# An SSD layer on one core: first weight chunk and x loaded in halves, constants by need, position softmax spread out, last state updates behind the second norm

## The chip, the core and the metric

The kernel runs on one core of one Trainium2 chip, in one launch, all in fp32. The metric is device time in microseconds (us); the figure of a kernel is the median of its runs. The core has five engines with their own instruction streams, which meet only at semaphores: TensorE (PE; its weight loads are listed as PEld), VectorE (DVE), ScalarE (ACT), GpSimd (POOL) and SyncE (SP), which here does nothing but start DMA transfers. ACT and POOL start a few transfers too. SP's transfers run on the queue listed as q1, ACT's on the one listed as q10.

## What is computed

One step of a two-layer decoder trunk on 256 prompt tokens and 8 sample tokens (264 columns, D = 1024). Layer 0 is a Mamba-2 SSD mixer, layer 1 a sparse attention; each is followed by a mixture of 16 experts. The change lies wholly in the SSD mixer, which the reference computes so (cut):

```
proj = h @ w_in                                  # z (2048), xbc (3072), dt (32)
conv = silu(conv_b + sum_k xpad[:, k:k+t] * conv_w[k])      # 4 taps over xbc
dt   = softplus(dt_raw + dt_bias);  cum = cumsum(dt * a_heads)
y    = einsum(cb * decay, x * dt) + (C . state) * exp(cum)
new_state = state * exp(cum_end) + einsum(x * dt * to_end, B)
y    = (y + d_skip * x) * silu(z)
y    = y * rsqrt(mean(y*y over a group of 512) + 1e-5) * norm_g     # 4 groups
out  = y @ w_out
```

For the 8 sample tokens the state (8 x 32 heads x 64 x 128, 1 MB a token) is read, decayed, updated and written out again. Apart from this, `pos_w` goes through a softmax over 64 positions, whose result only layer 1 uses, and the output `win_old` is a plain copy of `cache_win[:, 1:]`, 8 MB from DRAM to DRAM.

## The kernel before

**Order of the work.** Everything is written out by hand: each engine has one list of instructions for the SSD stage, and the waits on semaphores in it fix the order. Features lie on the 128 partitions and the 264 tokens along the free axis. `w_in` comes in ten chunks of 2 MB (`load_wk`, L239; each 128 x 4096, that is 8 k-slices of 512 columns) through three slots `wk[0..2]`; a chunk holds four output tiles, and a tile is 8 matmuls, which the trace shows as 16 records. PE first does the 32 columns of dt (L619, operand `wdt`), then tiles m = 1..24 of xbc (`conv_tile`, L487 to L496), then z between the head pairs.

**The start.** SP loads all of x, `wdt`, chunk 0, then 15 constants on one semaphore `ld_const` (L264 to L269), `pos_w` and the page table, chunks 1 and 2, `hsel`. DVE's list begins with the softmax of `pos_w` (L754 to L759, with one exponential by ACT at L408 in the middle). Behind it ACT takes dt from the first bank (L412) and works out softplus and decay (L412 to L418). Only then does ACT take conv tiles out of PSUM (L424, L425), DVE does the four taps (`conv`, L688 to L702) and ACT the silu (L381). After tile 5 PE turns dt by a transpose (`turn_dt`), DVE copies that out behind conv(6) (L772, L773), and after tile 7 PE needs the copy for the running sums (`cumulate`, from L520).

**The pairs.** For 16 pairs of heads PE makes a z tile and the y of a pair; ACT the decays (L449 to L453), the scaling of the sample states by `scale_state` (L391) and `take_z` (L385); DVE the weights (L725), `read_state` (L739), `y_out` (L729) and `add_state(t)` (L749), four instructions for each t = 4 b + g of token b and group g. How many `add_state` lie in which pair is said by `new_by` (L210): up to t = 20 by pair 13, t = 21 to 23 in pair 14, 24 to 26 in pair 15, 27 behind the pairs.

**States, and the buffers that they share.** State b lies in buffer `std[b % 4]`. `store_state(b)` waits until all four groups of b are updated, and writes it out (L246). The eight 1 MB parts of `w_out` go into slots that come free late; the last part shares its slot with states 2 and 6:

```
w_at = [ring[:, 1, 0:2048]] + [...] + [ring[:, 1, 2048:CH]]
std = [..., ring[:, 1, o + 2048: ...] for o in (0, 2 * CH)]       # std[2] is w_at[7]
```

So SP's list (L312 to L326) has, one behind the other:

```
store_state(5)
load_b(sp, 7)
store_state(6)
sp.wait_ge(st_out[2], 32)         # state 6 has landed in DRAM
load_w(7)                         # w_out rows 1792 to 2047, k = 14 and 15
sp.wait_ge(st_done, NG)
load_unit(sp, 0, 4, ring[:, 1, CH:2 * CH])
... store ssm_prompt, store_state(7), load_unit 5, then units 1, 2, 0 and 3
```

**The end of the stage.** Sample gating (L830), squares (ACT L468), `mean_square` by PE (L591), roots by ACT (L405), the four `normalize(g)` by DVE (L836, L838). PE makes `state(g)` (L599) in between and then the output projection `out_part(m, g)` (L609): groups 0 to 2 of six output tiles, `mean_square(3)`, group 3 of the same six (its first tile waits for `w_out` part by part, `ld_w[k // 2]`), then tiles 6 and 7. ACT, after it has copied the last prompt state out (L475), starts the copy `win_old` on its own queue (L478). When PE has read the slots, SP loads the first expert weights (L110), and layer 0's mixture of experts begins; further units are loaded as PE frees slots.

Of the kernel before, what the change touches and what calls it, by code (L numbers as in the profile page):

```python
# [16 lines left out]
ALU = mybir.AluOpType  # L17
ACT = mybir.ActivationFunctionType
AX = mybir.AxisListType
# [39 lines left out]
def trunk(nc, I, O):  # L59
    root = ExitStack()  # L60
    with root:
# [86 lines left out]
        with ExitStack() as ssd:  # L148
            def sb(name, shape, dt=F32):
# [60 lines left out]
            new_by = [min(2 * i, 16) if i < 9 else 16 + i - 8 if i < 14 else 21 + 3 * (i - 13) for i in range(NPAIR)]  # L210

            (ld_x, ld_dt, ld_pos, ld_hsel, pos_d, pos_a, pads, dt_abs, dt_ready, da_ready, conv_done, silu_done, conv_out,
# [4 lines left out]
                    "ld_x", "ld_dt", "ld_pos", "ld_hsel", "pos_d", "pos_a", "pads", "dt_abs", "dt_ready", "da_ready", "conv_done", "silu_done", "conv_out",  # L217
# [17 lines left out]
            with nc.Block() as block:  # L235
                @block.sync
                def _(sp):
                    def load_wk(c):
                        sp.dma_start(wk[c % 3], I["ssd_w_in"][wk_src[c]]).then_inc(ld_wk[c % 3], 16)  # L239
# [24 lines left out]
                    for dst, name in ((convp, "conv_params"), (taps[:, :, 0:3, :], "conv_state"),  # L264
                                      (ident[:], "ident"), (ones[:], "ones"), (m384[:], "m384"), (lnp[:], "lnp"),
                                      (rw[:], "router_w"), (rbias[:], "router_bias"),
                                      (epst[:], "eps"), (iota64[:], "slot_numbers"), (lower4[:], "lower4"), (heads[:], "heads"), (normg[:], "norm_g"),
                                      (iotaT[:], "token_numbers"), (tokid[:], "token_ids")):
# [107 lines left out]
                def _(act):  # L376
                    A = nc.scalar.activation

                    def silu(m):
                        act.wait_ge(conv_done, m)  # L380
                        A(cv[:, conv_at[m - 1], :], cacc[:, m % 2, :], ACT.Silu).then_inc(silu_done, 1)  # L381
# [55 lines left out]
                    silu(JC)  # L437
                    take_z(0)
# [44 lines left out]
                def _(pe):  # L483
# [3 lines left out]
                    def conv_tile(m):  # L487
                        c, s = (m - 1) // 4, ((m - 1) // 4) % 3
                        if m % 4 == 1:
# [4 lines left out]
                        for k in range(KD):  # L494
                            last = mm(pt[m % 4][:, 0:T], wc[:, k, ((m - 1) % 4) * P:((m - 1) % 4 + 1) * P], xT[:, k, :], start=k == 0, stop=k == KD - 1)  # L495
                        last.then_inc(tile_done, 1)  # L496
# [12 lines left out]
                    def turn_dt():  # L509
                        pe.wait_ge(dt_ready, 1)  # L510
                        for q in range(QT):
# [104 lines left out]
                    pe.wait_ge(ld_x, 16)  # L616
                    pe.wait_ge(ld_dt, 16)
# [67 lines left out]
                def _(dve):  # L685
# [67 lines left out]
                    dve.wait_ge(ld_pos, 32)  # L753
                    dve_step(dve, V.tensor_reduce(wst[:], wb[:], AX.X, ALU.max))  # L754
                    V.tensor_tensor(wb[:], wb[:], wst[:].unsqueeze(2).to_broadcast([P, 4, BLK]), ALU.subtract).then_inc(pos_d, 1)
# [3 lines left out]
                    V.tensor_tensor(wb[:], wb[:], wst[:].unsqueeze(2).to_broadcast([P, 4, BLK]), ALU.mult)  # L759
                    dve.wait_ge(ld_const, 16 * 15)  # L760
# [7 lines left out]
                    for m in range(1, NT):  # L768
                        conv(m)
                        if m == 6:  # L770
                            dve.wait_ge(tr_done, 1)
                            V.tensor_copy(dtt[:], aux[:, 0:2 * NH].rearrange("p (q h) -> p q h", q=QT))  # L772
                            V.tensor_copy(dtat[:], aux[:, 2 * NH:4 * NH].rearrange("p (q h) -> p q h", q=QT).unsqueeze(2).to_broadcast([P, QT, 2, NH])).then_inc(tr_taken, 1)  # L773
                        elif m == 8:
# [5 lines left out]
                        elif m == 11:  # L780
# [3 lines left out]
                            V.tensor_tensor(bcp[:], cv[:, JX:JX + NG, SEQ:T], cv[:, JX + NG:JC, SEQ:T], ALU.mult).then_inc(bc_pe, 1)  # L784
                        elif m == 13:
# [26 lines left out]
                    for i in range(NPAIR):  # L812
# [16 lines left out]
                    dve.wait_ge(z_silu, 2)  # L829
                    V.tensor_tensor(c3, c3, zs[:, :, SEQ:T], ALU.mult).then_inc(s_gated, 1)  # L830
# [1329 lines left out]
```

## Time and profile before

| | us |
|---|---|
| median of 3 runs | 1167.97 (1164.39 to 1169.42) |
| the profiled execution: time | 1171.1 |
| its span (first to last instruction) | 1169.3 |
| PE busy in it | 1051.3 (90%) |
| DVE, ACT, POOL busy | 469.3, 297.0, 133.3 |
| SSD stage: last output tile of PE ends | 299.6 |

Times in rows are us from the span's start unless marked ns. A busy time is the union of an engine's instructions; a row with xN merges N instructions of the same line. "[3.9 <-ACT z L385]" is idle time ahead of the row and what ended it. The ends of matmuls are modelled. The granted clock of PE is given as a share of its full 2.4 GHz: 1.00, or 0.50 (1.2 GHz), or a mean of the two over a stretch.

### The profile page before, as it was taken

What the parts mean: (1) busy time and instruction counts of PE and PEld (TensorE: products, weight loads), DVE (VectorE), ACT (ScalarE), POOL (GpSimd) and SP (SyncE); (2) the same over time, 40 slices, a digit from 0 to 9 for tenths busy, and PEclk for the clock granted to TensorE, in tenths of its full rate; (3) what the DMA queues carried; (4) which work ended last, traced back from release to release, by engine and by line L of the source; (5) the groups of instructions that cost most, each with busy time, mean ns of one, the idle gap of its engine ahead of it and who ended that gap; (6) DMA issues with size and microseconds to landing.
All of it is one profiled execution on the core that took longest, in us unless ns stands there. A gap on an engine that the chain in (4) does not pass through costs nothing. (4 is left out here: it accounts for less than half of the span.)

```text
span 1169.3 us, 14744 instructions
## 1 busy us (share of the span) xinstructions
PE 1051.3 (90%) x5243; PEld 658.4 (56%) x5243; DVE 469.3 (40%) x1383; ACT 297.0 (25%) x765; POOL 133.3 (11%) x121
## 2 busy tenths in 40 slices
PE   7899998698799999899799989779989999989868
PEld 5688775587554444344477875345755344444347
DVE  2769898932331112011355977472161111111132
ACT  2211798700321111111220015362051011101031
POOL 0000013300001000000004724452000000000000
PEclk9899998799988999999999998889988999999989
DMA  8744696675959999999556975949368899999901
GB/s 287 248 163 149 220 278 215 198 281 198 399 225 408 427 429 428 425 427 428 213 216 235 339 262 178 370 136 382 128 265 370 363 427 426 428 428 426 417 4 38
DMA packets 88943, 347.36 MB, mean 297 GB/s; under 512 B 14690, under 2 KB 52578, under 8 KB 72322
## 3 DMA queue, kind: packets, MB, share of 16 engines
q1 hardware_dynamic: 81186, 313.57, 69.3%
q10 hardware_dynamic: 5376, 24.40, 5.3%
q0 software_dynamic: 2304, 8.39, 1.8%
q8 instruction: 45, 0.74, 0.3%
q14 instruction: 32, 0.26, 0.1%
HBM read 331.66 MB, written 23.04 MB: 303 GB/s over the span
## 5 line engine op out<-in xcount | busy, mean ns | idle before, releaser
L1097 PE MATMUL mh<-expert_ring,x_packed 128*64 128x512 f32 x768 | 173.0, 606 | 14.6 <-DMA expert_ring<-in_moe_w_up 12.7
L1349 DVE TENSOR_TENSOR hid<-mh,silu_gate 128x512 f32<-128x512 f32 x16 | 11.1, 692 | 374.8 <-PE mh L1097 325.9
L1097 PEld LDWEIGHTS mh<-expert_ring,x_packed 128*64 128x64 f32 x768 | 58.2, 140 | 126.3 <-issue 124.3
L1119 PE MATMUL mo<-expert_ring,hid_T 128*64 128x512 f32 x384 | 89.1, 618 | 1.4 <-ACT hid_T L1218 1.4
L495 PE MATMUL ss<-xT,expert_ring 128*128 128x264 f32 x384 | 90.0, 395 | 0.0
L1563 PE MATMUL na<-xT,expert_ring 128*128 128x264 f32 (+1 forms) x336 | 78.8, 398 | 6.1 <-DMA expert_ring<-in_nsa_w_in 3.3
L495 PEld LDWEIGHTS ss<-xT,expert_ring 128*128 128x128 f32 x384 | 73.8, 195 | 13.8 <-issue 0.8
L1563 PEld LDWEIGHTS na<-xT,expert_ring 128*128 128x128 f32 (+1 forms) x336 | 64.6, 193 | 20.2 <-DMA expert_ring<-in_nsa_w_in 4.1
L506 PE MATMUL ss<-xT,expert_ring 128*128 128x264 f32 x256 | 64.1, 406 | 6.1 <-ACT z L385 6.1
L1179 PE MATMUL mg<-acc,expert_ring 128*128 128x264 f32 x256 | 61.7, 406 | 7.2 <-ACT acc L883 7.2
L1097 PE MATMUL mh<-expert_ring_more,x_packed 128*64 128x512 f32 x256 | 58.3, 609 | 7.7 <-DMA expert_ring_more<-in_moe_w_up 3.6
L1252 POOL DMA_INDIRECT x_rows_packed<-x_rows,slot_token_int x16 | 15.6, 973 | 430.6 <-DVE slot_token_int L1312 219.2
L609 PE MATMUL ss<-conv_out,expert_ring 128*128 128x264 f32 x256 | 59.2, 394 | 4.9 <-DVE conv_out L838 4.2
L1179 PEld LDWEIGHTS mg<-acc,expert_ring 128*128 128x128 f32 x256 | 51.4, 202 | 17.5 <-issue 8.0
L506 PEld LDWEIGHTS ss<-xT,expert_ring 128*128 128x128 f32 x256 | 49.3, 198 | 19.5 <-ACT z L385 9.3
L1119 PEld LDWEIGHTS mo<-expert_ring,hid_T 128*64 128x64 f32 x384 | 27.4, 142 | 55.0 <-issue 51.2
L609 PEld LDWEIGHTS ss<-conv_out,expert_ring 128*128 128x128 f32 x256 | 49.7, 195 | 14.2 <-DVE conv_out L838 4.6
L1218 ACT ACTIVATE hid_T<-mo 128x512 f32<-128x512 f32 x16 | 9.6, 599 | 171.8 <-PE mo L1106 171.8
L1097 PEld LDWEIGHTS mh<-expert_ring_more,x_packed 128*64 128x64 f32 x256 | 20.1, 140 | 44.3 <-issue 41.9
L1227 ACT ACTIVATE y_slots<-mo 128x512 f32<-128x512 f32 x32 | 17.4, 595 | 108.8 <-PE mo L1119 108.8
L1130 PE MATMUL mo<-scatter_gates,y_slots 128*128 128x264 f32 x128 | 40.6, 399 | 2.4 <-ACT y_slots L1227 2.4
L126 POOL TENSOR_TENSOR expert_ring<-expert_ring,pos_softmax 128x1024 f32<-128x1024 f32 x14 | 39.4, 2839 | 20.6 <-DMA expert_ring<-in_cmp_pages 20.6
(377 smaller groups left out, 1541.1 us busy)
## 6 DMA issues: line engine op xcount, KB each, us to landing
expert_ring<-in_moe_w_down SPq DMA_DIRECT2D x24, 2048.0 KB, 22.3
expert_ring<-in_moe_w_gate SPq DMA_DIRECT2D x24, 2048.0 KB, 17.2
expert_ring<-in_moe_w_up SPq DMA_DIRECT2D x24, 2048.0 KB, 23.5
expert_ring<-in_ssd_w_in SPq DMA_DIRECT2D x10, 2048.0 KB, 7.9
expert_ring_more<-in_moe_w_gate SPq DMA_DIRECT2D x8, 2048.0 KB, 14.7
expert_ring_more<-in_moe_w_up SPq DMA_DIRECT2D x8, 2048.0 KB, 19.2
expert_ring_more<-in_moe_w_down SPq DMA_DIRECT2D x8, 2048.0 KB, 22.5
expert_ring<-in_cmp_pages SPq DMA_DIRECT2D x40, 256.0 KB, 4.5
```

The costliest lines, as they stand in the source:

```text
L126: return eng.tensor_tensor(x, x, wb[:, a:a + 1, :].unsqueeze(1).to_broadcast([P, NPG, 2, BLK]), ALU.mult)
L495: last = mm(pt[m % 4][:, 0:T], wc[:, k, ((m - 1) % 4) * P:((m - 1) % 4 + 1) * P], xT[:, k, :], start=k == 0, stop=k == KD - 1)
L506: last = mm(z_bank[:, 0:T], wc[:, k, (j % 4) * P:(j % 4 + 1) * P], xT[:, k, :], start=k == 0, stop=k == KD - 1)
L609: last = mm(o_bank[m][:, 0:T], w_at[k // 2][:, (k % 2) * D + m * P:(k % 2) * D + (m + 1) * P], cv[:, k, :], start=k == 0, stop=k == JX - 1)
L1097: last = mm(hb[w][s * CAP:(s + 1) * CAP, :], xg[:, k, s * CAP:(s + 1) * CAP], unit(6 * i + 2 * w + s)[:, k * FF:(k + 1) * FF], start=k == ...
L1119: last = mm(ob[2 + a][s * CAP:(s + 1) * CAP, :], ht[:, k, s * CAP:(s + 1) * CAP], unit(6 * i + 4 + s)[:, o:o + 512], start=k == 0, stop=k ...
L1130: mm(sc_bank[d % 4][:, 0:T], ys[:, d * P:(d + 1) * P], sgt[:, i, :], start=True, stop=True).then_inc(sc_done, 1)
L1179: last = mm(gb[m % 2][:, 0:T], wc[:, k, (m % 4) * P:(m % 4 + 1) * P], acc[:, k, :], start=k == 0, stop=k == KD - 1)
L1227: A_(ys[:, a * 512:(a + 1) * 512], ob[2 + a][:], ACT.Copy).then_inc(ys_ok, 1)
L1252: nc.gpsimd.indirect_dma_start(xrow[:, i % 2, :], None, x_rows[L][:, :], bass.IndirectOffsetOnAxis(idxi[:, i:i + 1], 0)).then_inc(row[i % ...
L1349: V.tensor_tensor(hid[:], hb[1][:], sg[:], ALU.mult).then_inc(hid_ok, 1)
L1563: last = mm(pb[m % 8][0:M, 0:T], wc[:, k, (m % 4) * P:(m % 4) * P + M], xT[:, k, :], start=k == 0, stop=k == KD - 1)
```

## The change

Five edits, all in the SSD stage. x and chunk 0 come in halves, in the order x half 1, chunk half 1, x half 2, `wdt`, chunk half 2; PE does the first four k-slices of tiles 1 to 3 ahead of dt, and the other four behind it. Four constants (`heads`, `ones`, `conv_params`, `conv_state`) get a semaphore of their own, `ld_first`; the other eleven follow chunk 1, and `pos_w` and the page table follow chunk 2. The softmax is cut up: maximum and subtraction go to DVE's place m = 12, the exponential to ACT behind the last silu, sum, reciprocal and product to the end of DVE's list ahead of the output tiles. `new_by` ends at 21, so `add_state(21)` to `add_state(27)` run behind `normalize(1)`, and `normalize(3)` runs ahead of `add_state(28)` to `(31)`. The gating of the sample rows (L830) moves up behind the last weights.

```diff
-            new_by = [min(2 * i, 16) if i < 9 else 16 + i - 8 if i < 14 else 21 + 3 * (i - 13) for i in range(NPAIR)]
+            new_by = [min(2 * i, 16) if i < 9 else min(16 + i - 8, 21) for i in range(NPAIR)]
 SP:
-                    sp.dma_start(xT[:], I["xT"].rearrange("(k p) t -> p k t", p=P)).then_inc(ld_x, 16)
+                    sp.dma_start(xT[:, 0:4, :], x_src[:, 0:4, :]).then_inc(ld_x, 16)
+                    sp.dma_start(wk[0][:, 0:2048], I["ssd_w_in"][wk_src[0]][:, 0:2048]).then_inc(ld_half, 16)
+                    sp.dma_start(xT[:, 4:8, :], x_src[:, 4:8, :]).then_inc(ld_x2, 16)
                     sp.dma_start(wdt.rearrange("p k n -> p (k n)"), I["ssd_w_dt"]).then_inc(ld_dt, 16)
-                    load_wk(0)
-                    for dst, name in ((convp, "conv_params"), (taps[:, :, 0:3, :], "conv_state"),
+                    sp.dma_start(wk[0][:, 2048:CH], I["ssd_w_in"][wk_src[0]][:, 2048:CH]).then_inc(ld_wk[0], 16)
+                    for dst, name in ((heads[:], "heads"), (ones[:], "ones"), (convp, "conv_params"), (taps[:, :, 0:3, :], "conv_state")):
+                        sp.dma_start(dst, I[name]).then_inc(ld_first, 16)
+                    load_wk(1)
 ...                     (the other eleven constants, on ld_const)
+                    load_wk(2)
                     sp.dma_start(wb[:], I["pos_w"]).then_inc(ld_pos, 16)
                     sp.dma_start(ptab[:], I["page_table"]).then_inc(ld_pos, 16)
-                    load_wk(1)
-                    load_wk(2)
 ACT:
-                    act.wait_ge(pos_d, 1)
-                    A(wb[:], wb[:], ACT.Exp).then_inc(pos_a, 1)
-                    act.wait_ge(ld_const, 16 * 15)
+                    act.wait_ge(ld_first, 64)
 ...
                     silu(JC)
+                    act.wait_ge(pos_d, 1)
+                    A(wb[:], wb[:], ACT.Exp).then_inc(pos_a, 1)
                     take_z(0)
 PE:
                     pe.wait_ge(ld_x, 16)
+                    pe.wait_ge(ld_half, 16)
+                    for m in range(1, 4):
+                        conv_tile(m, range(4))
+                    pe.wait_ge(ld_x2, 16)
                     pe.wait_ge(ld_dt, 16)
 ...                     (dt, as before)
                     for m in range(1, NT):
-                        conv_tile(m)
+                        conv_tile(m, range(4, KD) if m < 4 else range(KD))
 ...                     (turn_dt, and DVE behind m = 6, wait for ld_const, 16 * 11)
 DVE:
-                    dve.wait_ge(ld_pos, 32)
-                    dve_step(dve, V.tensor_reduce(wst[:], wb[:], AX.X, ALU.max))
-                    V.tensor_tensor(wb[:], wb[:], ... ALU.subtract).then_inc(pos_d, 1)
-                    dve.wait_ge(pos_a, 1)
-                    dve_step(dve, V.tensor_reduce(wst[:], wb[:], AX.X, ALU.add))
-                    dve_step(dve, V.reciprocal(wst[:], wst[:]))
-                    V.tensor_tensor(wb[:], wb[:], ... ALU.mult)
-                    dve.wait_ge(ld_const, 16 * 15)
+                    dve.wait_ge(ld_first, 64)
 ...                     (at m == 12: wait for ld_pos, maximum, subtraction)
                         weights(2 * i + 1)
+                        if i == NPAIR - 1:
+                            dve.wait_ge(z_silu, 2)
+                            V.tensor_tensor(c3, c3, zs[:, :, SEQ:T], ALU.mult).then_inc(s_gated, 1)
 ...
-                    dve.wait_ge(z_silu, 2)
-                    V.tensor_tensor(c3, c3, zs[:, :, SEQ:T], ALU.mult).then_inc(s_gated, 1)
                     y_out(JX - 1)
 ...
                     dve.wait_ge(s_sum, 1)
-                    add_state(27)
                     normalize(0)
                     normalize(1)
+                    for t in range(21, 28):
+                        add_state(t)
                     normalize(2)
+                    normalize(3)
                     for t in range(28, NPC):
                         add_state(t)
-                    normalize(3)
+                    dve.wait_ge(pos_a, 1)
+ ...                    (sum, reciprocal, product of the softmax)
```

SP's list behind `hsel`, ACT's list behind the pairs with the start of `win_old`, and PE's order behind dt stay as they were.

## Rows read from the trace of the kernel before

**Rows 1.** Busy time by stretch: length, engines' busy us, granted clock, DMA share, GB/s.

```profile
30.00:48.00 18.00, 13.70 (x57) 10.97 (x57) 14.10 (x53) 3.48 (x13) 0.00 (x0) 0.81 0.77 245
...
350.00:420.00 70.00, 68.24 (x333) 32.00 (x331) 11.93 (x31) 8.47 (x16) 4.85 (x5) 0.95 1.00 420
```

**Rows 2.** Chronological view, 0 to 30 us: start, us, engine, line, what, idle before it.

```profile
6.52 5.41 PE L619 MATMUL ss<-xT,b_tok 128*32 128x264 f32 x16 [6.52 <-DMA b_tok<-in_ssd_w_dt]
11.86 18.35 PE L495 MATMUL ss<-xT,expert_ring 128*128 128x264 f32 x80
...
20.98 0.46 ACT L412 ACTIVATE dt<-ss,head_params 32x264 f32<-32x264 f32 x1
...
26.29 0.17 DVE L694 COPY last_prompt<-decay 128x3 f32<-128x3 f32 x1 [0.60 <-ACT weights_sbm L425]
```

**Rows 3.** Chronological view of PE: running sums, tiles behind them, two later z tiles.

```profile
42.19 0.64 PE L520 MATMUL ss<-dta_tok,m 128*128 128x32 f32 x2 [4.30 <-DVE dta_tok L773]
...
45.94 11.70 PE L495 MATMUL ss<-xT,expert_ring 128*128 128x264 f32 x48
...
134.16 3.83 PE L506 MATMUL ss<-xT,expert_ring 128*128 128x264 f32 x16 [1.02 <-ACT z L385]
...
181.37 6.81 PE L506 MATMUL ss<-xT,expert_ring 128*128 128x264 f32 x16 [3.93 <-ACT z L385]
```

**Rows 4.** Waits of DVE, 28 to 122 us: total us, times, longest.

```profile
DVE last_prompt L694 <- ACT weights_sbm L425: 18.8, 9, 6.4
```

**Rows 5.** Chronological view of ACT, 120 to 124 us.

```profile
122.67 1.28 ACT L440 ACT_TABLE_LOAD   x1
```

**Rows 6.** Chronological view of DVE, 218 to 245 us.

```profile
218.51 1.03 DVE L725 TENSOR_TENSOR weights_sbm<-decay,cb_masked 128x384 f32<-128x384 f32 x2 [0.49 <-ACT decay L453]
...
222.99 0.29 DVE L830 TENSOR_TENSOR conv_out<-conv_out,z 128x128 f32<-128x128 f32 x1
...
240.34 4.28 DVE L749 SCALAR_TENSOR_TENSOR expert_ring<-b_spread,dt_x_dec,expert_ring 128x128 f32<-128x128 f32 x16
```

**Rows 7.** Chronological view of ACT, 218 to 224 us.

```profile
218.74 2.44 ACT L391 ACTIVATE expert_ring<-expert_ring,expanded 128x128 f32<-128x128 f32 x8
223.31 0.31 ACT L468 ACTIVATE z<-conv_out 128x128 f32<-128x128 f32 x1 [2.13 <-DVE conv_out L830]
```

**Rows 8.** Chronological view of PE, the output projection.

```profile
235.81 32.28 PE L609 MATMUL ss<-conv_out,expert_ring 128*128 128x264 f32 x144 [0.73 <-issue]
...
272.69 26.87 PE L609 MATMUL ss<-conv_out,expert_ring 128*128 128x264 f32 x112 [4.15 <-DVE conv_out L838]
```

**Rows 9.** Chronological view of the issues by ACT and SP, 227 to 284 us.

```profile
227.94 0.39 SPq L246 DMA_DIRECT2D out_ssm_sample<-expert_ring  x1
233.03 0.33 SPq L259 DMA_DIRECT2D expert_ring<-in_ssd_w_out  x1
...
235.12 0.86 ACTq L478 DMA_DIRECT2D out_win_old<-in_cache_win  x1
...
244.64 39.01 SPq L246 DMA_DIRECT2D out_ssm_sample<-expert_ring  x1
```

**Rows 10.** DMA issues, 225 to 235 us: count, KB each, us from issue to landing.

```profile
expert_ring<-in_ssd_w_out SPq DMA_DIRECT2D x1, 1024.0 KB, 5.1
```

**Rows 11.** DMA issues, 235 to 245 us, same columns.

```profile
out_ssm_prompt<-expert_ring SPq DMA_DIRECT2D x1, 1024.0 KB, 51.0
out_ssm_sample<-expert_ring SPq DMA_DIRECT2D x1, 1024.0 KB, 45.1
```

**Rows 12.** DMA queue of ACT, 239.5 to 242 us: packets, MB, share of 16 engines.

```profile
q10 hardware_dynamic: 8, 0.52, 54.6%
```

**Rows 13.** DMA queues of ACT and SP, 255 to 265 us, same columns.

```profile
q10 hardware_dynamic: 32, 2.09, 48.4%
q1 hardware_dynamic: 30, 0.08, 1.9%
```

**Rows 14.** Waits of SP's queue, 298 to 420 us: total us, times, longest.

```profile
SPq L110 <- PE mo L1031: 35.8, 1, 35.8
```

More of the change, by code:

```diff
@@ L209, in trunk @@
             read_by = [min(NPC, 8 + 3 * (i + 1) // 2 if i < 8 else 20 + 2 * (i - 7)) for i in range(NPAIR)]
-            new_by = [min(2 * i, 16) if i < 9 else 16 + i - 8 if i < 14 else 21 + 3 * (i - 13) for i in range(NPAIR)]
-            (ld_x, ld_dt, ld_pos, ld_hsel, pos_d, pos_a, pads, dt_abs, dt_ready, da_ready, conv_done, silu_done, conv_out,
+            new_by = [min(2 * i, 16) if i < 9 else min(16 + i - 8, 21) for i in range(NPAIR)]
+            (ld_x, ld_x2, ld_half, ld_first, ld_dt, ld_pos, ld_hsel, pos_d, pos_a, pads, dt_abs, dt_ready, da_ready, conv_done, silu_done, conv_out,
              tr_done, tr_taken, cum_pe, cum_ready, exp_pe, ex_ready, bc_pe, bc_rows_out, yd_ready, cb_done, cb_ready, bc_done, seg_done, exp_done, w_done,
@@ L216, in trunk @@
                 stage_sem("s_" + n) for n in (
-                    "ld_x", "ld_dt", "ld_pos", "ld_hsel", "pos_d", "pos_a", "pads", "dt_abs", "dt_ready", "da_ready", "conv_done", "silu_done", "conv_out",
+                    "ld_x", "ld_x2", "ld_half", "ld_first", "ld_dt", "ld_pos", "ld_hsel", "pos_d", "pos_a", "pads", "dt_abs", "dt_ready", "da_ready", "conv_done", "silu_done", "conv_out",
                     "tr_done", "tr_taken", "cum_pe", "cum_ready", "exp_pe", "ex_ready", "bc_pe", "bc_rows_out", "yd_ready", "cb_done", "cb_ready", "bc_done", "seg_done", "exp_done", "w_done",
@@ L259, in load_w @@
                         sp.dma_start(w_at[n], I["ssd_w_out"][n]).then_inc(ld_w[n], 16)
-                    sp.dma_start(xT[:], I["xT"].rearrange("(k p) t -> p k t", p=P)).then_inc(ld_x, 16)
+                    x_src = I["xT"].rearrange("(k p) t -> p k t", p=P)
+                    sp.dma_start(xT[:, 0:4, :], x_src[:, 0:4, :]).then_inc(ld_x, 16)
+                    sp.dma_start(wk[0][:, 0:2048], I["ssd_w_in"][wk_src[0]][:, 0:2048]).then_inc(ld_half, 16)
+                    sp.dma_start(xT[:, 4:8, :], x_src[:, 4:8, :]).then_inc(ld_x2, 16)
                     sp.dma_start(wdt.rearrange("p k n -> p (k n)"), I["ssd_w_dt"]).then_inc(ld_dt, 16)
-                    load_wk(0)
-                    for dst, name in ((convp, "conv_params"), (taps[:, :, 0:3, :], "conv_state"),
-                                      (ident[:], "ident"), (ones[:], "ones"), (m384[:], "m384"), (lnp[:], "lnp"),
+                    sp.dma_start(wk[0][:, 2048:CH], I["ssd_w_in"][wk_src[0]][:, 2048:CH]).then_inc(ld_wk[0], 16)
+                    for dst, name in ((heads[:], "heads"), (ones[:], "ones"), (convp, "conv_params"), (taps[:, :, 0:3, :], "conv_state")):
+                        sp.dma_start(dst, I[name]).then_inc(ld_first, 16)
+                    load_wk(1)
+                    for dst, name in ((ident[:], "ident"), (m384[:], "m384"), (lnp[:], "lnp"),
                                       (rw[:], "router_w"), (rbias[:], "router_bias"),
-                                      (epst[:], "eps"), (iota64[:], "slot_numbers"), (lower4[:], "lower4"), (heads[:], "heads"), (normg[:], "norm_g"),
+                                      (epst[:], "eps"), (iota64[:], "slot_numbers"), (lower4[:], "lower4"), (normg[:], "norm_g"),
                                       (iotaT[:], "token_numbers"), (tokid[:], "token_ids")):
                         sp.dma_start(dst, I[name]).then_inc(ld_const, 16)
+                    load_wk(2)
                     sp.dma_start(wb[:], I["pos_w"]).then_inc(ld_pos, 16)
                     sp.dma_start(ptab[:], I["page_table"]).then_inc(ld_pos, 16)
-                    load_wk(1)
-                    load_wk(2)
                     sp.dma_start(hsel, I["hsel"]).then_inc(ld_hsel, 16)
@@ L485, in _, with conv_tile @@
                     tri = m384[:, 0:P]
-                    def conv_tile(m):
+                    def conv_tile(m, ks=range(KD)):
                         c, s = (m - 1) // 4, ((m - 1) // 4) % 3
-                        if m % 4 == 1:
+                        if m % 4 == 1 and ks[-1] == KD - 1:
                             pe.wait_ge(ld_wk[s], 16 * (c // 3 + 1))
@@ L493, in conv_tile @@
                         wc = wk[s].rearrange("p (k n) -> p k n", k=KD)
-                        for k in range(KD):
+                        for k in ks:
                             last = mm(pt[m % 4][:, 0:T], wc[:, k, ((m - 1) % 4) * P:((m - 1) % 4 + 1) * P], xT[:, k, :], start=k == 0, stop=k == KD - 1)
-                        last.then_inc(tile_done, 1)
+                        if ks[-1] == KD - 1:
+                            last.then_inc(tile_done, 1)
                     def z_tile(j):
@@ L510, in turn_dt @@
                         pe.wait_ge(dt_ready, 1)
+                        pe.wait_ge(ld_const, 16 * 11)
                         for q in range(QT):
@@ L773, in _ @@
                             V.tensor_copy(dtat[:], aux[:, 2 * NH:4 * NH].rearrange("p (q h) -> p q h", q=QT).unsqueeze(2).to_broadcast([P, QT, 2, NH])).then_inc(tr_taken, 1)
+                            dve.wait_ge(ld_const, 16 * 11)
                         elif m == 8:
@@ L784, in _ @@
                             V.tensor_tensor(bcp[:], cv[:, JX:JX + NG, SEQ:T], cv[:, JX + NG:JC, SEQ:T], ALU.mult).then_inc(bc_pe, 1)
+                        elif m == 12:
+                            dve.wait_ge(ld_pos, 32)
+                            dve_step(dve, V.tensor_reduce(wst[:], wb[:], AX.X, ALU.max))
+                            V.tensor_tensor(wb[:], wb[:], wst[:].unsqueeze(2).to_broadcast([P, 4, BLK]), ALU.subtract).then_inc(pos_d, 1)
                         elif m == 13:
@@ L839, in _ @@
                     dve.wait_ge(s_sum, 1)
-                    add_state(27)
                     normalize(0)
                     normalize(1)
+                    for t in range(21, 28):
+                        add_state(t)
                     normalize(2)
+                    normalize(3)
                     for t in range(28, NPC):
                         add_state(t)
-                    normalize(3)
+                    dve.wait_ge(pos_a, 1)
+                    dve_step(dve, V.tensor_reduce(wst[:], wb[:], AX.X, ALU.add))
+                    dve_step(dve, V.reciprocal(wst[:], wst[:]))
+                    V.tensor_tensor(wb[:], wb[:], wst[:].unsqueeze(2).to_broadcast([P, 4, BLK]), ALU.mult)
                     for m in range(KD):
```

2 lines of the change are left out of this document (removed).

## The prediction, made before the change was run

> **What bounds the kernel now.** I read the busy time by stretch first. The last part is fed by transfers: from 350 us the DMA engines are at a share of 1.00 and move 420 GB/s [rows 1]. But that stage can't begin before the SSD stage ends: SP's queue stands 35.8 us until layer 0's mixture releases its next slot [rows 14], and slots under `w_out` come free only as PE reads them. So the question is when PE ends the output projection, now at 272.69 + 26.87 = 299.6 us [rows 8]; what that moves, the end moves with.
>
> Second, the chronological view of PE in this stage. PE is the bound almost throughout, and its gaps are: the start (6.52 us, for x and `wdt`) [rows 2], 4.30 us ahead of the running sums, for DVE [rows 3], the end of the pairs, and 4.15 us ahead of group 3 of the projection, for `normalize(3)` [rows 8].
>
> Third, the issues and the transfers at the end of the stage, because SP's order has stores and the last part of `w_out` behind the state updates that are moved. ACT starts the 8176 KB copy `win_old` at 235.12 us [rows 9]. What SP issued before it landed fast: state 6 left at 227.94, its landing let `load_w(7)` start at 233.03 [rows 9], and that landed in 5.1 us [rows 10]. What SP issued behind it crawled: the 1024 KB prompt state took 51.0 us and state 7 took 45.1 us [rows 11], and SP stood 39.01 us in the issue of the latter [rows 9]. The queues say why: in 10 us the copy moved 32 packets of 65 KB and SP's queue 30 packets, 0.08 MB in all, while it had a backlog [rows 13]. One packet goes for one, whatever its size; a state row has 512 bytes. The copy takes about half of the 16 engines (48.4% and 54.6%) [rows 12, 13], so half of a store waits for it.
>
> **The change, part by part.** Times are moments of the profiled execution, shifted.
>
> *Halves at the start.* PE now waits for half of x and half of chunk 0, 528 + 1024 KB where it was 1056 + 128 KB: 368 KB more, at 420 GB/s [rows 1] 0.9 us, so it begins at 7.4. Then come 24 records of conv tiles (18.35 / 80 = 0.229 us each, 5.5 us) and dt (11.86 - 6.52 = 5.3 us) [rows 2]: dt is ready at 18.2. PE's total work is the same and ends 0.9 us later. But ACT takes dt at 20.98 today [rows 2], since the softmax and all 15 constants come first; now it takes it at 18.2, 2.8 us earlier. From there to `conv(1)` at 26.29 [rows 2] and through six convs DVE and ACT run as they did, so the sums begin at 39.4 instead of 42.19 [rows 3]. PE's tile 7 ends at 42.19 - 4.30 + 0.9 = 38.8: DVE stays the later, by 0.6 us. Gain **2.8 us**. Bound: if ACT's first function loads a table without the exponential, one load of 1.28 us [rows 5] goes off the gain.
>
> *The clock there.* The granted clock is 0.81 between 30 and 48 us [rows 1]; behind the wait the sums ran 3.75 us and the next 48 records 11.70 us [rows 3], 0.244 each against 32.28 / 144 = 0.224 in the projection [rows 8]. At full clock that is 1.0 us less, and up to 1.9 us in the sums: between 0 and 2.9. A tile behind a wait of 1.02 us took 3.83, one behind 3.93 us took 6.81 [rows 3]; the new wait is nearer to the short one, but the sums are small matmuls. I take half, **1.5 us**.
>
> *Constants and queues.* SP's queue is moved round: chunk 1 goes ahead of eleven constants (about 5 us by 420 GB/s), first needed by `turn_dt` behind tile 5, near 31 us. The cover is 10 us; gone, PE would wait there. `ld_first` holds four small transfers, which land ahead of dt at 18.2; `hsel`, `pos_w` and the page table lie further behind and are needed tens of us later. Cost nothing. POOL's queue is untouched.
>
> *Softmax.* Its maximum and subtraction move between convs, where DVE waited 18.8 us in nine waits [rows 4]; two small instructions vanish in that. Sum, reciprocal and product go where DVE waits for output tiles. Both nothing. The exponential goes ahead of `take_z(0)`, behind which PE's next z tile is queued: the table load of 1.28 us [rows 5], which was behind it, and an activation like L412's 0.46 us [rows 2]. Between 0 and 1.7 us; PE has transposes in between, and the load falls away later. I take a **loss of 0.4**. The Trainium skill, ScalarE: Activation LUTs (What ACT_TABLE_LOAD costs), puts a switch of tables at about 2.66 us with its drain; the upper end would then be 3.1. The row shows 1.28 for the load and nothing of a drain, and 1.28 is what I use.
>
> *End of the pairs.* Without the adds, the gating L830 follows the weights: 218.51 + 1.03 = 219.5 instead of 222.99 [rows 6]. ACT, however, scales states until 218.74 + 2.44 = 221.2 and squares at 223.31 now [rows 7]. So ACT is late next, and the gain is 223.31 - 221.2 = **2.1 us**, for the means, the roots, the prompt state and `win_old` alike. The adds of pair 14 gave nothing: the weights behind them waited for ACT's decay anyway [rows 6].
>
> So PE is 2.8 + 1.5 - 0.4 + 2.1 = **6.0 us** earlier when the projection starts (235.81 to 229.8 [rows 8]). Seven adds, 28 instructions at 4.28 / 16 = 0.27 us [rows 6], are 7.5 us ahead of `normalize(2)`, which PE wants two groups later, 21 us on: covered. `normalize(3)` waits for a root behind PE's own matmul, so the 4.15 us stay.
>
> *What the moved updates release.* The adds stand behind `normalize(1)`, which is not done when PE starts at 229.8. `add_state(23)` releases `store_state(5)`, `add_state(27)` `store_state(6)`, not before 237. `win_old` starts at 235.12 - 6.0 = 229.1. Both stores thus come behind the copy, and on SP behind them, in order, stand `load_w(7)`, which waits for state 6 to land, and the expert units.
>
> The price: first packets of the copy came 4.4 us behind its issue (239.5) [rows 9, 12], with 2 MB of unit 4 ahead of them. Now nothing is ahead: between its own issue, 0.9, and 4.4; I take 3.5, so 232.6. Before, two 1 MB stores stood behind the copy, and the second landed at 244.64 + 45.1 = 289.7, 50.1 us past the first packet. State 5 and 6 take their places. Unit 4 no longer shares the engines with the copy: 0 to 5 us off, I take 3; 0.6 for `load_b(7)` on. State 6 lands at 232.6 + 47.7 = 280.3, `load_w(7)` at 280.3 + 0.2 + 5.1 = 285.6. PE wants it at 272.69 - 6.0 + 1.0 = 267.7, so it **stands 18 us** in the first tile of group 3. Then 108 of 112 records remain, 25.9 us, and a slow restart of 0 to 1.7 us more (0.8): end at 312.3 instead of 299.6.
>
> **Sum:** +12.7 us. Against the profiled execution, 1171.1 us (span 1169.3), 1183.8; that execution is 3.1 above the median of 1168.0, so about **1180**. With every bound at its end the sum is +5.5 to +21.5: 1173 to 1189.
>
> **Rivals.**
> - *The stores slip through* (other side). State 6 would have to land by 262.4, so that `load_w(7)` is there at 267.7. For it: half of the engines are free of the copy. Against it: a store needs all its parts, and 30 packets in 10 us [rows 13] are far from the 1024 that wait. Then 6.0 us are won, 1162.
> - *Larger turns.* Were a turn of SP's queue a dozen pieces, 32 turns in 10 us [rows 13] would carry half of state 5 in 25 us and more than half of state 6's by the copy's end near 273; state 6 lands near 275, +7.4 us, 1175. The Trainium skill, DMA: Bandwidth & Descriptors (Queues, rings and completion order), says that each engine takes turns between queues and drains a whole packet, typically 9 to 17 descriptors. By 30 against 32 [rows 13] a turn carried one; the round robin agrees, the size doesn't.
> - *The experts take part of it back.* Units 4 and 5 now arrive during the projection's tail, and 2 MB less, 5 us, stand ahead of the others: 1175. Against it: the first expert waits for the router, not for weights.
> - *The start brings nothing* (the change doesn't do what it says there): PE begins later, the clock falls anyway, a table load comes on top; the copy starts later too. 1184.
>
> **Chances.** Forecast 0.70, slip through 0.08, larger turns 0.05, experts 0.05, no start gain 0.12. A measurement here tells 0.5%, 5.8 us, from no change. Slower by more: 0.80, from the forecast without its low tail, and the last; within: 0.15, that tail, part of the middle rivals and of the first; faster: 0.05. The range takes the first rival in, at 1163, and reaches to 1189.
>
> **What would show it.** Right: ACT's dt (L412) near 18, the sums near 39 with a wait under 1.5 us; stores of states 5 and 6 issued after `win_old` and landing some 40 us later; the longest wait of PE in the stage at L609, on a transfer of `in_ssd_w_out`, 14 to 24 us; the tail otherwise shifted alike. Wrong: `load_w(7)` landed before 268, or that wait under 5 us; or the next stage's first expert starting less late than the projection ends.

## The result, and the profile after

The changed kernel takes 1180.29 us, the median of 4 runs (1178.81 to 1181.59), against 1168.70 us for the kernel before in the same comparison: a ratio of 1.0103, 95% interval 1.0068 to 1.0137. It is slower by about 12 us. (Each ratio is worked out from the fast runs of one comparison, and can differ a little from the quotient of the medians.) The profiled execution has a span of 1179.8 us at a mean granted clock of 0.942.

The question was when PE ends the output projection. The chronological view of PE in the changed kernel answers it (start, duration, engine, line, what; in brackets the idle time before it and what ended it):

```profile
7.13 8.46 PE L499 MATMUL ss<-xT,expert_ring 128*128 128x264 f32 x24 [7.13 <-DMA expert_ring<-in_ssd_w_in]
15.53 3.75 PE L629 MATMUL ss<-xT,b_tok 128*32 128x264 f32 x16
...
41.90 0.41 PE L526 MATMUL ss<-dta_tok,m 128*128 128x32 f32 x2 [2.29 <-DVE dta_tok L776]
...
44.09 12.42 PE L499 MATMUL ss<-xT,expert_ring 128*128 128x264 f32 x48
...
232.56 32.28 PE L615 MATMUL ss<-conv_out,expert_ring 128*128 128x264 f32 x144 [0.73 <-issue]
269.43 2.13 PE L615 MATMUL ss<-conv_out,expert_ring 128*128 128x264 f32 x4 [4.15 <-DVE conv_out L847]
286.02 25.98 PE L615 MATMUL ss<-conv_out,expert_ring 128*128 128x264 f32 x108 [14.46 <-DMA expert_ring<-in_ssd_w_out]
312.93 3.80 PE L881 MATMUL mg<-xT,ones 128*128 128x264 f32 x16 [0.94 <-PEq L235]
```

Against [rows 2, 3, 8]: the sums begin 0.29 us earlier, the projection 3.25 us earlier (235.81 before). Then group 3 stops after four records for 14.46 us, for `w_out`, and the projection ends at 286.02 + 25.98 = 312.0, where it ended at 299.56: 12.4 us later. In the list of PE's waits up to 345 us this one is first:

```profile
PE ss L615 <- DMA expert_ring<-in_ssd_w_out: 14.5, 1, 14.5
PE ss L499 <- DMA expert_ring<-in_ssd_w_in: 7.1, 1, 7.1
```

Why `w_out` was late stands in the issues. First the one of ACT, then those of SP (start and length of the issue itself), both of the changed kernel:

```profile
231.86 0.84 ACTq L482 DMA_DIRECT2D out_win_old<-in_cache_win  x1
```

```profile
236.39 0.39 SPq L246 DMA_DIRECT2D out_ssm_sample<-state_dec  x1
236.82 35.96 SPq L230 DMA_DIRECT2D b_spread<-bc_rows  x1
273.21 1.35 SPq L246 DMA_DIRECT2D out_ssm_sample<-expert_ring  x1
281.15 0.34 SPq L259 DMA_DIRECT2D expert_ring<-in_ssd_w_out  x1
281.54 0.42 SPq L110 DMA_DIRECT2D expert_ring<-in_moe_w_down  x1
282.00 0.43 SPq L101 DMA_DIRECT2D out_ssm_prompt<-expert_ring  x1
282.48 9.17 SPq L246 DMA_DIRECT2D out_ssm_sample<-expert_ring  x1
```

The store of state 5 leaves 4.5 us behind the copy `win_old`. Behind it SP stands 35.96 us in the issue of `load_b(7)`, a transfer of 256 KB. State 6 leaves when the copy is over, and only its landing lets `load_w(7)` go, at 281.15. The queues between 255 and 265 us (packets, MB, share of the 16 engines):

```profile
q10 hardware_dynamic: 32, 2.09, 48.4%
q1 hardware_dynamic: 32, 0.02, 0.5%
```

It is [rows 13] again, with another store: 32 packets of the copy, 65 KB each, against 32 of SP's, one for one. It was not so from the first. Between 235 and 245 us the same view, with the issues of that window, has:

```profile
q10 hardware_dynamic: 32, 2.09, 49.1%
q1 hardware_dynamic: 1048, 0.53, 17.6%
out_ssm_sample<-state_dec SPq DMA_DIRECT2D x1, 1024.0 KB, 41.1
b_spread<-bc_rows SPq DMA_DIRECT2D x1, 256.0 KB, 41.3
```

So 0.53 MB, half of state 5 (2048 rows of 512 bytes), went out at once. That fits the half of the engines that the copy leaves free; which engine took which row was not read. The other half crawled, and state 5 landed after 41.1 us, `load_b(7)` after 41.3. Once the copy is gone the same sizes are quick. The issues from 272 and from 276 us (KB, us from issue to landing):

```profile
out_ssm_sample<-expert_ring SPq DMA_DIRECT2D x1, 1024.0 KB, 7.9
```

```profile
expert_ring<-in_ssd_w_out SPq DMA_DIRECT2D x1, 1024.0 KB, 4.8
```

At the start, the chronological view of ACT shows why dt brought so little:

```profile
19.38 1.28 ACT L414 ACT_TABLE_LOAD   x1 [19.38 <-PE ss L629]
20.68 0.47 ACT L414 ACTIVATE dt<-ss,head_params 32x264 f32<-32x264 f32 x1
...
120.32 1.28 ACT L441 ACT_TABLE_LOAD   x1
121.61 0.42 ACT L441 ACTIVATE pos_softmax<-pos_softmax 128x256 f32<-128x256 f32 x1
```

dt is ready at 15.53 + 3.75 = 19.28, but the first table load, which ran at 0.73 us in the kernel before, now stands behind that wait. ACT takes dt at 20.68 instead of 20.98 [rows 2].

### The profile page after: what moved, and what is told of

Its sections match the earlier page's. It is cut to its first block and busy times, and to the rows that moved or that the text cites. A ratio compares the mean times of both kernels' runs of the same rounds, so it can differ in the third digit from the quotient of the medians.

```text
span 1179.8 us, 14747 instructions
## 1 busy us (share of the span) xinstructions
PE 1051.6 (89%) x5243; PEld 659.5 (56%) x5243; DVE 463.9 (39%) x1383; ACT 296.2 (25%) x765; POOL 140.0 (12%) x121
## 5 line engine op out<-in xcount | busy, mean ns | idle before, releaser
L499 PE MATMUL ss<-xT,expert_ring 128*128 128x264 f32 x384 | 93.7, 406 | 7.1 <-DMA expert_ring<-in_ssd_w_in 7.1
L499 PEld LDWEIGHTS ss<-xT,expert_ring 128*128 128x128 f32 x384 | 76.3, 201 | 21.7 <-issue 7.9
L511 PE MATMUL ss<-xT,expert_ring 128*128 128x264 f32 x256 | 64.3, 407 | 6.3 <-ACT z L389 6.3
L511 PEld LDWEIGHTS ss<-xT,expert_ring 128*128 128x128 f32 x256 | 49.4, 198 | 20.0 <-ACT z L389 9.7
```

Source lines behind the costliest of these rows:

```text
L511: last = mm(z_bank[:, 0:T], wc[:, k, (j % 4) * P:(j % 4 + 1) * P], xT[:, k, :], start=k == 0, stop=k == KD - 1)
```

## The experiments

The theory: the moved updates put two stores of 512-byte rows behind a copy of 65 KB packets; the copy's end sets when `load_w(7)` starts, and PE waits for it. The rival places: the start, the wait on state 6 alone, the copy's packets alone.

**The updates back** (the changed kernel with the adds where they were).

```diff
-new_by = [min(2 * i, 16) if i < 9 else min(16 + i - 8, 21) for i in range(NPAIR)]
+new_by = [min(2 * i, 16) if i < 9 else 16 + i - 8 if i < 14 else 21 + 3 * (i - 13) for i in range(NPAIR)]
 dve.wait_ge(s_sum, 1)
+add_state(27)
 normalize(0); normalize(1)
-for t in range(21, 28): add_state(t)
 normalize(2)
-normalize(3)
 for t in range(28, NPC): add_state(t)
+normalize(3)
```

> The changed kernel with the state updates back where they were (pairs 14 and 15, one behind the pairs, four ahead of normalize(3)); new start and early gating stay. If state 6's store behind the copy is the price: state 6 leaves ahead of the copy, PE has no wait on in_ssd_w_out, the projection ends near 296 us, and the time is 1164 to 1168 us, 12 to 16 below the changed kernel. If the new start or the changed order of ACT costs the time, it stays at 1176 to 1181.

It takes 1169.17 us, 0.9990 of the kernel before (0.9952 to 1.0028): the loss is gone, but the other parts bring no gain that shows, where I had expected one. PE in this kernel:

```profile
234.60 32.28 PE L615 MATMUL ss<-conv_out,expert_ring 128*128 128x264 f32 x144 [0.73 <-issue]
271.48 26.87 PE L615 MATMUL ss<-conv_out,expert_ring 128*128 128x264 f32 x112 [4.15 <-DVE conv_out L847]
```

Against the changed kernel this prices the move of the updates by itself: the move starts the projection 234.60 - 232.56 = 2.0 us earlier and ends it 312.0 - 298.35 = 13.7 us later.

**The updates alone** (the kernel before with that diff reversed, and nothing else).

> The kernel before with the moved state updates alone (new_by ends at 21, seven adds behind normalize(1), normalize(3) ahead of the last four); its start and softmax are the old ones. If the store behind the copy is the price: a wait of 13 to 17 us at the first tile of group 3, the projection ends near 312 us, 1178 to 1183 us. If the new start costs the time: 1165 to 1169, as before.

It takes 1188.15 us, 1.0162 (1.0075 to 1.0249), so this part alone makes all of the loss. PE waits 16.1 us for `w_out`, and SP's issues repeat the pattern:

```profile
237.28 0.40 SPq L246 DMA_DIRECT2D out_ssm_sample<-state_dec  x1
237.72 38.23 SPq L230 DMA_DIRECT2D b_spread<-bc_rows  x1
275.99 1.52 SPq L246 DMA_DIRECT2D out_ssm_sample<-expert_ring  x1
284.03 0.33 SPq L259 DMA_DIRECT2D expert_ring<-in_ssd_w_out  x1
```

The time is 5 us above the forecast's upper end, inside a wide interval.

**No copy** (the changed kernel without `win_old`; that output is not written).

```diff
-act.dma_start(O["win_old"], I["cache_win"][:, 1:, :]).then_inc(win_out, 16)
-sp.wait_ge(win_out, 16)
```

> The changed kernel without the copy win_old; that output is not written. If the copy holds the stores up: states 5 and 6 land within about 7 us of their issue, load_w(7) lands near 255, no wait on in_ssd_w_out, projection ends near 296, 1160 to 1167 us. If the updates come too late in themselves (DVE, SP's order), the wait stays and the time is above 1175.

It takes 1166.52 us, 0.9983 (0.9944 to 1.0023). With the adds still moved, SP's queue runs through, and no wait on `w_out` is left:

```profile
235.68 0.40 SPq L246 DMA_DIRECT2D out_ssm_sample<-state_dec  x1
236.11 1.74 SPq L230 DMA_DIRECT2D b_spread<-bc_rows  x1
239.88 0.39 SPq L246 DMA_DIRECT2D out_ssm_sample<-expert_ring  x1
245.99 0.34 SPq L259 DMA_DIRECT2D expert_ring<-in_ssd_w_out  x1
```

The issue of `load_b(7)` takes 1.74 us instead of 35.96, and state 6 has landed 6.1 us after its issue, when `load_w(7)` goes. So the later adds cost the 12 us only together with the copy.

**The copy early** (issued by POOL behind conv tile 5, at 30.99 us, when no store is about).

```diff
+pool.wait_ge(tile_done, 6)
+pool.dma_start(O["win_old"], I["cache_win"][:, 1:, :]).then_inc(win_out, 16)
 to_end(0)
...
-act.dma_start(O["win_old"], I["cache_win"][:, 1:, :]).then_inc(win_out, 16)
```

> The changed kernel with the copy win_old issued by POOL behind conv tile 5 (near 31 us), where PE is the bound and the DMA engines are half idle, and not by ACT near 232. If the moved updates cost only through the copy that their stores run into: states 5 and 6 land within 8 us, load_w(7) near 251, no wait on in_ssd_w_out, the expert units come as early as in e1 or earlier, the projection ends near 297 and the time is 1162 to 1168 us, 12 to 18 below the changed kernel. If the updates' place costs in another way too: 1174 or more. A copy that holds up chunks of w_in or the state loads would show as waits of PE between 60 and 130 us.

It takes 1167.59 us, 1.0003 (0.9968 to 1.0038). All bytes are moved and all outputs written, and the 12 us are gone: it is the collision that costs, not the copy's bytes. SP's queue runs through, as with no copy:

```profile
235.66 1.75 SPq L230 DMA_DIRECT2D b_spread<-bc_rows  x1
245.60 0.34 SPq L259 DMA_DIRECT2D expert_ring<-in_ssd_w_out  x1
```

The DMA share from 48 to 118 us is 0.68, where it is 0.49 in the changed kernel.

**The copy in pieces of 1 KB** (two transfers, each half a row).

```diff
-act.dma_start(O["win_old"], I["cache_win"][:, 1:, :]).then_inc(win_out, 16)
+for h in range(2):
+    act.dma_start(O["win_old"][:, :, 256 * h:256 * (h + 1)], I["cache_win"][:, 1:, 256 * h:256 * (h + 1)]).then_inc(win_out, 16)
```

> The changed kernel with the same copy cut into pieces of 1 KB (two transfers, 256 columns each), so that the bytes, the queue and the moment of issue stay and only the size of a packet changes. If the queues take turns packet by packet whatever the size: a turn of the copy is now 1 KB, state 6 lands before 260, no wait on in_ssd_w_out, 1162 to 1170 us. If it is the copy's bytes that hold the stores up (a share of the bandwidth): the wait stays at 10 us or more and the time near 1178.

The mechanism came out, the time didn't: 1199.69 us, 1.0246 (1.0152 to 1.0340). The queues between 245 and 255 us:

```profile
q1 hardware_dynamic: 2193, 1.23, 40.5%
q10 hardware_dynamic: 1136, 1.16, 32.9%
```

SP's queue now moves 1.23 MB in 10 us, where the changed kernel's moves 0.02 in the same window; `load_w(7)` goes at 261.52 and PE's stop at `w_out` is gone. But the copy, issued at 232.98, is not over before about 326 us, and the stage ends only when it is. In the view of PE:

```profile
270.55 26.88 PE L616 MATMUL ss<-conv_out,expert_ring 128*128 128x264 f32 x112 [4.15 <-DVE conv_out L848]
326.27 5.53 PE L882 MATMUL mg<-xT,ones 128*128 128x264 f32 x16 [28.85 <-PEq L235]
```

I had forgotten that end: SP's list waits for `win_out` before it closes the stage.

**The copy late** (ACT waits for `load_w(7)` before it issues the copy).

```diff
-act.dma_start(O["win_old"], I["cache_win"][:, 1:, :]).then_inc(win_out, 16)
 square(3)
+act.wait_ge(ld_w[7], 16)
+act.dma_start(O["win_old"], I["cache_win"][:, 1:, :]).then_inc(win_out, 16)
 root(3)
```

> The changed kernel with ACT's copy win_old issued behind square(3) and a wait for load_w(7) to land; same bytes, same packets. If the order of stores and copy is the price: load_w(7) lands near 251 us, the copy runs from there to about 293, no wait on in_ssd_w_out, the projection ends near 297 and the time is 1164 to 1170 us. If the moved updates cost by themselves: 1176 to 1181.

It missed: 1187.56 us, 1.0172 (1.0130 to 1.0214). `load_w(7)` goes at 246.38 and PE doesn't stop for it; the projection ends at 296.0. But the copy, issued at 251.40, now lies on what comes behind. SP:

```profile
273.27 21.37 SPq L246 DMA_DIRECT2D out_ssm_sample<-expert_ring  x1
302.33 0.35 SPq L110 DMA_DIRECT2D expert_ring<-in_moe_w_down  x1
...
305.33 0.38 SPq L984 DMA_DIRECT2D expert_ring_more<-in_pT  x1
305.76 0.46 SPq L985 DMA_DIRECT2D expert_ring_more<-in_ple_proj  x1
```

State 7 stands in its issue, and the expert units, `pT` and `ple_proj` behind it leave 7 to 22 us later than in the kernel with no copy (279.96, 297.82, 298.25). PE pays 9.4 us at the stage's end and 5.4 us for `ple_proj`.

**A slot of its own for the last part of `w_out`** (it goes to another slot and is loaded ahead of state 5; expert unit 4, whose slot it takes, moves to the end of SP's list).

```diff
-w_at = [...] + [ring[:, 1, 2048:CH]]
+w_at = [...] + [ring[:, 1, CH:CH + 2048]]
+sp.wait_ge(st_done, NG)
+load_w(7)
 store_state(5); load_b(sp, 7); store_state(6)
-sp.wait_ge(st_out[2], 32)
-load_w(7)
-sp.wait_ge(st_done, NG)
-load_unit(sp, 0, 4, ring[:, 1, CH:2 * CH])
...
 load_unit(sp, 0, 3, ring[:, 1, 0:CH])
+load_unit(sp, 0, 4, ring[:, 1, CH:2 * CH])
```

> The changed kernel with the last part of w_out in a slot that no state uses (the one of x times dt, free behind the last state matmul), loaded ahead of store 5; expert unit 4 follows at the end. Stores and copy collide as before. If the link from state 6 to load_w(7) is what makes the collision cost time: stores of 5 and 6 still land late (near 280), but no wait on in_ssd_w_out, projection ends near 297, 1164 to 1170 us. If late stores cost time in another way as well: above 1174.

It missed as well: 1182.42 us, 1.0149 (1.0109 to 1.0189). The link I blamed is cut, PE's projection runs through and ends at 297.5, and the wait turns up later:

```profile
PE mo L1044 <- DMA expert_ring_more<-in_ple_proj: 10.8, 1, 10.8
```

Six units leave between 291.6 and 297.9, and `ple_proj` at 299.35 stands behind them. Some of this is the edit's own, since unit 4 now leaves there; how much wasn't measured.

**The table early** (the changed kernel; the exponential of `a_log`, which loads the table, stands ahead of the wait for dt).

```diff
 act.wait_ge(ld_first, 64)
+act_step(act, A(na[:], heads[:, 1:2], ACT.Exp))
 act.wait_ge(pads, 1)
 act.wait_ge(tile_done, 1)
 act_step(act, A(dt[:], pt[0][0:NH, 0:T], ACT.Identity, bias=heads[:, 0:1]))
-A(na[:], heads[:, 1:2], ACT.Exp).then_inc(tile_taken, 1)
+A(na[:], na[:], ACT.Copy).then_inc(tile_taken, 1)
```

> The changed kernel with the exponential of a_log ahead of ACT's wait for dt, so that the table load that stood behind that wait (1.28 us at 19.4) is done before. If that load took most of the start's gain: ACT takes dt at 19.4 instead of 20.7, the running sums begin 1.3 us earlier (40.6 instead of 41.9) and the copy too; the time falls by about 1 us, which this measurement can't tell from none (1177 to 1181). If something else held dt back, the sums stay at 41.9.

It takes 1182.02 us, 1.0129 (1.0090 to 1.0167). ACT has its table at 0.73 and takes dt at 19.59, 1.1 us earlier; PE's sums begin at 40.81, also 1.1 earlier. The time doesn't show it, and the view of PE says why:

```profile
231.20 32.28 PE L616 MATMUL ss<-conv_out,expert_ring 128*128 128x264 f32 x144 [0.73 <-issue]
...
285.01 26.64 PE L616 MATMUL ss<-conv_out,expert_ring 128*128 128x264 f32 x108 [15.78 <-DMA expert_ring<-in_ssd_w_out]
```

The projection and the copy begin 1.36 and 1.35 us earlier (the copy is issued at 230.51). `load_w(7)` goes 1.1 us earlier, at 280.06, and PE resumes 1.0 earlier. But behind its longer wait PE takes 26.64 us for the 108 records instead of 25.98, so the projection ends only 0.35 earlier.

**dt first** (the kernel with the updates back and the table early, and x, `wdt` and chunk 0 whole again in their old order; constants by need, the spread softmax and the early gating stay).

```diff
-sp.dma_start(xT[:, 0:4, :], x_src[:, 0:4, :]).then_inc(ld_x, 16)
...
+sp.dma_start(xT[:], x_src).then_inc(ld_x, 16)
 sp.dma_start(wdt.rearrange("p k n -> p (k n)"), I["ssd_w_dt"]).then_inc(ld_dt, 16)
+load_wk(0)
...
-for m in range(1, 4): conv_tile(m, range(4))
```

> The version of e1 (updates back in the pairs) with the early exponential and with x whole and dt first again, so that of the new start only the order of the constants and the softmax are left. If the constants and the softmax were what held dt back, and the halves only push dt behind 24 records of conv tiles: ACT takes dt near 14.5 us (when the four constants have landed), the sums begin near 38 with a wait of PE under 0.5 us, the projection ends near 294.5, 1162 to 1166 us. If the halves are what helps: dt not before 19, time as e1 (1167 to 1170).

It takes 1162.63 us, 0.9963 (0.9937 to 0.9988): the fastest, and the only one of these whose interval lies below the kernel before. ACT and PE at its start:

```profile
0.73 1.28 ACT L410 ACT_TABLE_LOAD   x1 [0.73 <-PEq L2152]
14.51 0.20 ACT L410 ACTIVATE neg_a<-head_params 32x1 f32<-32x1 f32 x1 [12.50 <-DMA weights_sbm<-in_conv_state]
14.75 0.47 ACT L413 ACTIVATE dt<-ss,head_params 32x264 f32<-32x264 f32 x1
```

```profile
38.74 0.41 PE L525 MATMUL ss<-dta_tok,m 128*128 128x32 f32 x2
```

dt is taken at 14.75, 6.2 us earlier than in the kernel before, and PE comes to the sums at 38.74 without a wait. The granted clock from 30 to 48 us is 1.00, where it was 0.81 [rows 1] and 0.91 in the changed kernel. The projection begins at 228.02 and ends at 291.57, 8.0 us earlier than before. So a gain at the start is there, and larger than forecast. The halves stood in its way: with the table early in both, ACT takes dt at 19.59 with them and at 14.75 without. What gives the gain over the kernel before is the constants by need and the spread softmax together; in the kernel before ACT's list stood until 20.65 us behind DVE's part of the softmax, whose operand came behind all 15 constants. The two were not tried one by one.

**Both together, and dt first with the early copy.** The dt-first kernel with the updates moved and the copy issued early by POOL; and the same with the updates back.

> e7's start (dt first, constants by need, early exponential) with the moved state updates of the change and the early copy. Without the collision the moved updates should give what they gave at the start of the projection (2 us, 232.6 in the changed kernel against 234.6 in e1): projection ends near 290, 1156 to 1161 us, below e7. If they give nothing beyond e7: 1160 to 1165.

> e7 with the early copy alone, updates in the pairs. By e3, where leaving the copy out gave about what the moved updates cost and little more: near e7, 1159 to 1163 us; the gap to e10 is then what the moved updates are worth, about 2 us in e10's favour.

Both missed: 1172.05 us, 1.0024 (0.9985 to 1.0062), and 1172.78 us, 1.0056 (1.0028 to 1.0084). PE in the first of them has a wait that the kernels so far did not have:

```profile
85.58 15.94 PE L499 MATMUL ss<-xT,expert_ring 128*128 128x264 f32 x64 [4.88 <-DMA expert_ring<-in_ssd_w_in]
```

SP stood 32.88 us in the issue of that chunk, at 43.60, beside the copy. In the kernel with halves the same early copy held SP up 26.3 us and PE came later, so nothing waited. In the second kernel the wait is 4.89 us. In the profiled executions its projection begins at 234.28, 6.3 us later than in the dt-first kernel, and its span is 4.8 us longer (1163.9 against 1159.1). But that execution is among the fastest of its kernel (1165.65 against a median of 1172.78). Between the medians without and with the early copy lie 10.2 us; the two were not run in one comparison (1167.12 and 1169.03 for the kernel before), and what makes up the rest stays open. The moved updates brought nothing here either: with them the projection begins at 234.72.

## Why the prediction came out, step by step

The time came out at 1180.3 for a forecast of 1180 (the sum gives 1180.7), in the forecast's own case: the chain from the copy over state 6 to `load_w(7)` and PE. That chain is shown by the runs. That the number fits within 1 us is partly luck, since several terms were off and nearly cancel.

- **PE's start** was forecast at 7.4 and came at 7.13. **dt** was forecast for 18.2 and was ready at 19.28. The first records of PE run slowly whichever they are, at a granted clock of 1.00 from 7 to 12 us: before, 16 dt records took 5.41 and the next ones 0.229 us each [rows 2]; now 24 conv records took 8.46 where I had 5.5, and dt 3.75 where I had 5.3. I had left the slow spell with dt. It is not the same in every execution: with the same start the copy-late and the early-copy kernels took 7.08 and 7.02 us for these 24 records, and dt was ready there at 17.9 and 18.0.
- **The table load** was named as a bound of 1.28 us and set to nothing. It was paid, and behind the wait, in all kernels with the change's order on ACT. With dt 1.1 us late besides, the 2.8 us became 0.3: this is the step that failed. The table-early kernel gives 1.1 us of it back.
- **The wait ahead of the sums** was 2.29 us instead of 0.6: PE came to it at 39.61, 0.8 us later than forecast, but DVE's copy of dt was ready only at 41.90, 2.5 us later. The sums themselves ran 2.2 us instead of 3.75 [rows 3], but the 48 records behind them 12.42 instead of 11.70; 1.56 - 0.72 = 0.84 of the 1.5 us. With the same start the copy-late and early-copy kernels show a granted clock of 0.81 from 30 to 48 us, where the changed kernel shows 0.91, so this term changes between executions.
- **The softmax** made PE wait 0.34 us for `take_z(0)`, forecast 0.4; PE's lead over the kernel before fell there by 0.5, from 1.08 to 0.58. The load at 120.32 took 1.28 us and the exponential followed at 121.61. The Trainium skill, ScalarE: Activation LUTs (What ACT_TABLE_LOAD costs), puts a switch of tables at about 2.66 us with its drain. The trace shows no drain behind this load.
- **The end of the pairs** was forecast at 2.1. In the changed kernel PE's lead grew there from 0.51 to 3.25, 2.7 us: its gap ahead of the means fell from 3.31 to 1.05, and the state matmuls behind it from 4.72 to 4.23. The updates-back kernel, where the gating stays early, prices the move of the updates at 2.0 of it. ACT was late next, as said.
- So PE came 3.25 us earlier to the projection, not 6.0, and wanted `w_out` at 271.56 instead of 267.7. That shortened the wait. It also let the copy leave later, since ACT issues it behind PE's work.
- **The copy** was forecast to leave at 229.1, to have its first packets 3.5 us later and state 6 landed at 280.3. It left at 231.86, 2.8 us later than forecast; the first packets came at 233.5, only 1.6 us behind the issue; and state 6 landed at 273.21 + 7.9 = 281.1. So the late issue was mostly made up by the short time to the first packet. One thing on the way was otherwise: I had state 6 crawl beside the copy. It never got there; state 5 and `load_b(7)` crawled, SP stood in the latter, and state 6 flew when the copy was gone. The landing is nearly the same, since the copy's end sets both.
- **The wait** was 14.46 us instead of 18: 3.9 less by PE's later arrival, 0.4 more by the later load. The last 108 records took 25.98 us where I had 26.7. So the end, 312.0, came near the forecast 312.3. The end hangs on the copy and not on when PE begins to wait; an earlier PE moves it only as far as it moves the copy's issue, as in the table-early kernel.
- **The stage behind** is 12.4 us later at the router, 9.6 at the first expert and 12.6 at 404 us; the span is 10.5 longer. Records of the same shape run there at another pace than before: the router's 16 took 4.11 us instead of 5.47, and later 42 of L1071 took 8.86 where those of L1057 took 6.55. An expert that starts less late than the projection ends was named as a sign of being wrong; it came, and the 2.8 us were lost again by 404 us. Of the signs of being right, dt near 18, the sums near 39 with a short wait, and a slow landing of state 6 did not come.

Of the rivals, the stores did not slip through, and the turns were not larger: 32 packets against 32. The Trainium skill, DMA: Bandwidth & Descriptors (Queues, rings and completion order), says that each engine takes turns between queues by packets of typically 9 to 17 descriptors. The turns agree, but a turn of SP's queue carried 0.02 MB / 32, about 600 bytes, near one row of a state. "The start brings nothing" was nearly true of the start, though not for its price: the end was set by the copy. The experts took nothing back that lasted up to 404 us; at the end of the span 2 of the 12.4 us are gone. The first rival's 1162 lies just outside the range that was meant to take it in.

## What to carry to other kernels

Before work that releases a store is moved back, look at what the queues carry at the new moment: here a 1 MB store of 512-byte rows, issued behind an 8 MB copy in 65 KB packets, landed only when the copy was over, and everything in order behind it on SP waited too. Cutting one link moves such a wait on; here the copy late, in small pieces, or around the slot cost 15 to 32 us over the kernel before, and the copy early made PE wait (4.9 us) once PE came sooner to the chunk beside it. At the start, put first the operand that the longest chain hangs on (here dt, in the dt-first kernel), ahead of keeping PE busy, and see that a function table is loaded before that chain's first wait.

## What the runs showed of the hardware beyond that

A copy of 8 MB in DRAM took from 231.86 to about 274 us in 65 KB packets, and from 232.98 to about 326 in pieces of 1 KB beside the same stores: 2.2 times as long. The issue of a 256 KB DMA held SP's queue for 36 to 40 us (35.96 in the changed kernel, 38.23 with the updates alone, 40.14 with the slot of its own), with a store that crawled ahead of it; with no copy the same issue took 1.74. And ACT's first table load ran at 0.73 us where one wait on a semaphore stands ahead of its first function, as in the kernel before and in the table-early kernel, and at 19.38 in the changed kernel, where three waits stand ahead of it. What decides this wasn't tried.
